# Stores of x between the stores of the tables, a fifth table buffer, and no joint of all engines ahead of the GLU

### What is the reference?

```python
h = rmsnorm(x, g_pre_mix) * (1.0 + scale_m) + shift_m      # scale, shift, gate = silu(c) @ w_ada + b_ada
u_a, v_a, u_b = split(h @ w_in)
y_a = chunk_mlp_mixer(u_a, v_a, ...)                       # 128x128 mixing over positions
y_b = s5_mixer(u_b, ...)                                   # S5 scan both ways, gelu, then
                                                           # y * sigmoid(y @ w_glu + b_glu)
mix = concat(rmsnorm(y_a, g_out_a), rmsnorm(y_b, g_out_b)) @ w_out
x = x + gate_m * rmsnorm(mix, g_post_mix)
h = rmsnorm(x, g_pre_ffn) * (1.0 + scale_f) + shift_f
x = x + gate_f * rmsnorm(square(relu(h @ w_ff1)) @ w_ff2, g_post_ffn)
```

### What does the change do?

In the prelude, SyncE stores two x tiles ahead of each of the tables 0 to 3, where it stored all eight ahead of table 0. TAB has five buffers. Tables 8 to 15 are all stored ahead of the loads of the last four x tiles, where four of them came behind those. GpSimd waits until the last x tile is loaded before it issues the first weight pieces of the slots. The strips, the copies act_cs and the quarters' squares change places in the orders of TensorE, ScalarE and VectorE. At the end of the main part the barrier is gone; pe_glu, dve_glu and pool_glu wait for what they need, and two of the loads of y for unit 1 are issued behind the last one of unit 0.

```diff
 TWO_PI = 2.0 * math.pi
-ENGINES = ("pe", "act", "dve", "pool", "sp")
 
...
 
-    def barrier(e, me):
-
-        mine = C("end_" + me)
-        mine.inc(e.drain())
-        for other in ENGINES:
-            if other != me:
-                e.wait_ge(C("end_" + other).sem, mine.n)
-
-
     A_G1 = A_HT + 8192
...
     TBK = [words(A_G1 + 1032 + i * 516, 516) for i in range(2)]
-    TAB = [words(A_G1 + 2064 + i * 1032, 1032).rearrange("p (g w n) -> p g w n", g=4, w=2) for i in range(4)]
+    NTAB = 5
+    TAB = [words(A_G1 + 2064 + i * 1032, 1032).rearrange("p (g w n) -> p g w n", g=4, w=2) for i in range(NTAB)]
     LAM = carve(A_HT, 192)
...
         xp = C("st_xpos", 16)
-        for gt in range(8):
-            e.wait_ge(dv.sem, dv["pos", gt])
-            xp.inc(e.dma_start(out=xpos_d[gt * 128:(gt + 1) * 128, :], in_=XS[gt]), gt)
+
+        def keep_x(t0, t1):
+            for gt in range(t0, t1):
+                e.wait_ge(dv.sem, dv["pos", gt])
+                xp.inc(e.dma_start(out=xpos_d[gt * 128:(gt + 1) * 128, :], in_=XS[gt]), gt)
 
...
             e.wait_ge(ac.sem, ac["cos", c])
-            C("st_tab%d" % (c % 4), 16).inc(e.dma_start(out=rec1_d[2 * c:2 * c + 2, :, 256:772].rearrange("g p w -> p g w"),
-                                                        in_=TAB[c % 4].rearrange("p (a g) w n -> p a (g w n)", a=2)), c)
+            C("st_tab%d" % (c % NTAB), 16).inc(e.dma_start(out=rec1_d[2 * c:2 * c + 2, :, 256:772].rearrange("g p w -> p g w"),
+                                                           in_=TAB[c % NTAB].rearrange("p (a g) w n -> p a (g w n)", a=2)), c)
 
         for c in range(8):
+            if c < 4:
+                keep_x(2 * c, 2 * c + 2)
             tables(c)
...
             xload(e, i)
-        for c in range(8, 12):
+        for c in range(8, 16):
             tables(c)
...
             xload(e, i)
-        for c in range(12, 16):
-            tables(c)
         for gt in range(8):
...
         ub.inc(e.dma_start(out=ub_d[0], in_=UBT.rearrange("p j u c -> p (j u c)")), 0)
-        for name in ("st_bt0", "st_bt1", "st_tab0", "st_tab1", "st_tab2", "st_tab3", "st_cs0", "st_cs1", "st_k0", "st_k1", "st_ub"):
+        for name in ("st_bt0", "st_bt1", "st_tab0", "st_tab1", "st_tab2", "st_tab3", "st_tab4", "st_cs0", "st_cs1", "st_k0", "st_k1", "st_ub"):
             c = C(name, 16)
...
                 done.inc(e.tensor_copy(out=dst[:, c * 16:c * 16 + 16].rearrange("p (g s) -> p g s", g=4),
-                                       in_=TAB[c % 4][:, :, w, 32:129:32]), ("tf", c))
+                                       in_=TAB[c % NTAB][:, :, w, 32:129:32]), ("tf", c))
+        xl = C("ld_xs7", 16)
+        e.wait_ge(xl.sem, xl[15])
         for i in range(32, len(psrc)):
...
         turn(1, 0, 16)
+        turn(2, 0, 8)
         strips(0)
-        turn(2, 0, 8)
+        turn(2, 8, 16)
         strips(1)
-        turn(2, 8, 16)
+        turn(3, 0, 8)
         strips(2)
-        turn(3, 0, 8)
+        turn(3, 8, 16)
         strips(3)
-        turn(3, 8, 16)
         return strips
...
             e.wait_ge(dv.sem, dv["tturn", c])
-            if c >= 4:
-                tab, po = C("st_tab%d" % (c % 4), 16), C("s_pool")
-                e.wait_ge(tab.sem, tab[c - 4])
-                e.wait_ge(po.sem, po["tf", c - 4])
-            tb = TAB[c % 4]
+            if c >= NTAB:
+                tab, po = C("st_tab%d" % (c % NTAB), 16), C("s_pool")
+                e.wait_ge(tab.sem, tab[c - NTAB])
+                e.wait_ge(po.sem, po["tf", c - NTAB])
+            tb = TAB[c % NTAB]
             done.inc(e.activation(out=tb[:, :, 1, :], in_=TBF[c % 2].rearrange("p (g n) -> p g n", g=4), func=AF.Sin, scale=-TWO_PI),
...
             squares(e, 8 + n)
-        act_cs(e, 0)
         start_root(e, 2)
...
             turned(e, 2, range(4 * n, 4 * n + 4))
+            if n == 1:
+                act_cs(e, 0)
+        act_cs(e, 1)
+        for n in range(4):
             squares(e, 12 + n)
-            if n == 1:
-                act_cs(e, 1)
-        act_cs(e, 2)
         start_root(e, 3)
         turned(e, 3, range(8))
+        act_cs(e, 2)
+        turned(e, 3, range(8, 16))
         act_cs(e, 3)
-        turned(e, 3, range(8, 16))
 
...
             if q in (0, 2) and k == 0:
-                for n in range(2 if q == 0 else 4):
-                    c = C("st_bt%d" % n if q == 0 else "st_tab%d" % n, 16)
-                    e.wait_ge(c.sem, c[6 + n if q == 0 else 12 + n])
+                for n in range(2 if q == 0 else NTAB):
+                    c = C("st_bt%d" % n if q == 0 else "st_tab%d" % ((11 + n) % NTAB), 16)
+                    e.wait_ge(c.sem, c[6 + n if q == 0 else 11 + n])
                 if q == 2:
...
                 e.wait_ge(done.sem, done.n)
-                if gt in (1, 3) and d == 0:
+                if gt in (0, 2) and d == 0:
                     start_rms(e, 2 + gt // 2, step)
...
             store_y(P)
-        for q in range(3):
-            yg_load(e, 1, q)
+        yg_load(e, 1, 0)
 
...
             sy = C("st_y2_%d" % k, 16)
-            e.wait_ge(sy.sem, sy.n)
+            e.wait_ge(sy.sem, sy[30 + k])
         for u in range(2):
             yg_load(e, u, 3)
+            if u == 0:
+                yg_load(e, 1, 1)
+                yg_load(e, 1, 2)
             if u == 0:
...
         for r, op in ((0, ALU.subtract), (1, ALU.add)):
+            if r == 0:
+                m_dv = C("m_dve")
+                e.wait_ge(m_dv.sem, m_dv["fs", 63])
             tt(t, F[:, :, 1 - r, :], s, ALU.mult)
...
         done, ac, dv = C("glu_pe"), C("glu_act"), C("glu_dve")
+        m_po, m_dv, m_ac = C("m_pool"), C("m_dve"), C("m_act")
+        e.wait_ge(m_po.sem, m_po["acc", 31])
+        e.wait_ge(m_dv.sem, m_dv["p", 63])
+        e.wait_ge(m_ac.sem, m_ac["y", 31, 1])
         for a in range(4):
...
         done, ac, pe_ = C("glu_dve"), C("glu_act"), C("glu_pe")
+        m_pe, m_po, m_ac = C("m_pe"), C("m_pool"), C("m_act")
+        e.wait_ge(m_pe.sem, m_pe["y", 31])
+        e.wait_ge(m_ac.sem, m_ac["y", 31, 1])
+        e.wait_ge(m_po.sem, m_po["acc", 31])
         done.inc(e.tensor_tensor(out=GCOL[0].rearrange("p (v k) -> p v k", v=2), in0=MODT[:, 32:48, :].rearrange("p k v -> p v k"),
...
         pe_main(e, strips)
-        barrier(e, "pe")
         pe_glu(e)
...
         act_main(e)
-        barrier(e, "act")
         act_glu(e)
...
         dve_main(e)
-        barrier(e, "dve")
         dve_glu(e)
...
         pool_main(e)
-        barrier(e, "pool")
         pool_glu(e)
...
         sp_main(e)
-        barrier(e, "sp")
         sp_glu(e)
```

### What does the profiler show before the change?

How to read it: one execution, slowest core, us unless ns; L and a number is a source line. 1 busy time by engine, 2 the same in 40 slices (tenths; PEclk the granted TensorE clock), 3 DMA queues, 4 the chain that set the end, 5 groups by cost and what they waited for, 6 DMA issues and landing times.

```text
span 3082.1 us, 43861 instructions; the slowest of 8 cores (3043.0 to 3082.1 us)
## 1 busy us (share of the span) xinstructions
PE 2692.1 (87%) x14636; PEld 1305.8 (42%) x14892; DVE 1747.8 (57%) x2658; ACT 752.8 (24%) x1384; POOL 544.1 (18%) x465
## 2 busy tenths in 40 slices
PE   1544999888476999999999999999699999999996
PEld 1344544444232444444444444444244444444442
DVE  6745477799767666234545545446334544545447
ACT  1355333333255444311010010003111001010013
POOL 1111022365533222100000000000410000000004
PEclk9986999999788999999999999999799999999998
DMA  9997788777647333555565555444864444444445
GB/s 220 168 265 182 154 170 180 154 164 145 147 108 151 137 123 123 118 88 93 86 105 87 93 86 92 73 83 83 225 131 82 73 78 79 72 83 70 81 69 191
DMA packets 185687, 378.47 MB, mean 123 GB/s; under 512 B 20656, under 2 KB 60400, under 8 KB 173568
## 3 DMA queue, kind: packets, MB, share of 16 engines
q0 software_dynamic: 105200, 207.63, 41.2%
q1 hardware_dynamic: 80272, 168.02, 17.3%
HBM read 508.18 MB, written 75.04 MB: 189 GB/s over the span
## 4 chain that ended last, share of the span: by engine, by line
PE 70%; DMA 11%; DVE 8%; issue 4%; POOL 3%; ACT 3%; SPq 1%; POOLq 1%; DVEq 0%; ACTq 0%
PE PS L1808 28%; PE PS L1833 26%; DMA SB<-w_ada 4%; PE PS L1737 3%; PE PS L1064 3%; DMA rec<-SB 3%; PE PS L1075 2%; PE PS L1083 1%; PE PS L1852 1%; DMA ys<-SB 1%; POOL SB L1702 1%; PE PS L571 1%; DVE SB L1295 1%; POOL SB L1719 1%; DMA SB<-ys 1%
## 5 line engine op out<-in xcount | busy, mean ns | idle before, releaser
L1808 PE MATMUL PS<-SB 128*128 128x512 bf16 x4010 | 883.7, 379 | 5.6 <-ACT SB L1964 1.0
L1833 PE MATMUL PS<-SB 128*128 128x512 bf16 x3763 | 839.0, 382 | 38.8 <-ACT SB L1928 32.8
L2064 DVE TENSOR_TENSOR SB<-PS,SB 128x512 f32<-128x512 f32 x928 | 636.0, 690 | 148.8 <-DVE SB L2064 92.5
L2050 DVE TENSOR_TENSOR SB<-SB 128x512 bf16<-128x512 f32 x256 | 186.9, 731 | 793.1 <-ACT SB L1964 793.1
L1808 PEld LDWEIGHTS PS<-SB 128*128 128x128 bf16 x4096 | 399.7, 98 | 482.5 <-issue 1.5
L1833 PEld LDWEIGHTS PS<-SB 128*128 128x128 bf16 x3840 | 377.2, 98 | 495.7 <-issue 48.3
L1964 ACT ACTIVATE SB<-PS 128x512 f32<-128x512 f32 x256 | 152.5, 597 | 1217.4 <-PE PS L1808 1169.8
L1605 POOL DMA_DIRECT2D SB<-w_ff x128 | 95.0, 742 | 1489.7 <-PE PS L1833 761.9
L1737 PE MATMUL PS<-SB 128*128 128x512 bf16 x1001 | 223.9, 382 | 11.0 <-ACT SB L1509 7.2
L1737 PEld LDWEIGHTS PS<-SB 128*128 128x128 bf16 x1024 | 100.7, 98 | 130.0 <-issue 14.4
L1083 PE MATMUL PS<-SB 128*128 128x512 bf16 x492 | 120.0, 393 | 16.8 <-DVE SB L1319 12.2
(11 more groups left out here) (202 smaller groups left out, 2355.6 us busy)
## 6 DMA issues: line engine op xcount, KB each, us to landing
SB<-w_ff POOLq DMA_DIRECT2D x128, 1024.0 KB, 8.4
SB<-w_ada POOLq DMA_DIRECT2D x80, 512.0 KB, 10.6
SB<-xp SPq DMA_DIRECT2D x16, 1024.0 KB, 6.3
ys<-SB SPq DMA_DIRECT2D x16, 1024.0 KB, 5.7
yp<-SB SPq DMA_DIRECT2D x15, 1024.0 KB, 4.5
SB<-rec SPq DMA_DIRECT2D x32, 386.0 KB, 4.9
rec<-SB SPq DMA_DIRECT2D x16, 516.0 KB, 21.1
SB<-xs SPq DMA_DIRECT2D x8, 1024.0 KB, 44.2
```

Of the source, the lines that this page charges most:

```text
L1808: mm = e.matmul(PS[(G * 8 + i) % 4][:, :], lhsT=wv[:, k, (cc % 2) * 128:(cc % 2 + 1) * 128], rhs=HTU[u][k][:, th * 512:(th + 1) * 512], st ...
L1833: mm = e.matmul(PS[4 + n % 4][:, :], lhsT=AT[G % 2][:, cc, t * 128:(t + 1) * 128], rhs=wv[:, cc, (nb % 2) * 512:(nb % 2 + 1) * 512], start ...
L2050: done.inc(e.tensor_tensor(out=AT[G % 2][:, cc, th * 512:(th + 1) * 512], in0=R, in1=R, op=ALU.mult), ("sq", G, i))
L2064: done.inc(e.tensor_tensor(out=fsl, in0=PS[bank][:, :], in1=fsl, op=ALU.add), ("f", G, n))
```

### How long did it take before?

| | before |
|---|---|
| time of the profiled execution | 3083.66 us |
| its span, slowest core | 3082.1 us (cores: 3043.0 to 3082.1) |
| PE busy | 2692.1 us, 87% |
| DVE busy | 1747.8 us, 57% |
| ACT busy | 752.8 us, 24% |
| POOL busy | 544.1 us, 18% |
| chain that ended last | PE 70%, DMA 11%, DVE 8%, issue 4% |
| HBM | 508.18 MB read, 75.04 MB written |

### What did the forecast say?

The prediction took the prelude as bound by ScalarE, and TensorE behind it, waiting for table stores in nearly full queues. Prelude 28 plus joint 9 made 37 us, and 3085.6 - 37 = 3048 us, range 3024 to 3070.

### Faster or slower?

Change in run time: -1.1%.

The kernel after takes 3048.02 us (median of four runs, 3044.77 to 3051.35), beside 3083.71 us for the kernel before (median of four runs, 3075.92 to 3480.2; 3081.79 without the last). The ratio is 0.9893, 95% interval 0.9868 to 0.9918: about 33 us faster, between 25 and 41. All ratios leave out slow executions such as that of 3480.2 us (where the cores are on record, those of one die or both were granted a lower clock); and as the kernel before itself had medians of 3079.5 to 3088.3 us in the three sets of runs behind the experiments, the times expected there are judged by the ratios. The profiled execution took 3051.35 us, its slowest core 3049.6 us (the cores 3028.8 to 3049.6).

The account below looks back on a forecast made before the run.

Parts of the forecast that it names:

- What bounds the prelude: Prelude: TensorE waits for ScalarE, ScalarE for table buffers whose stores haven't landed; queues nearly full, bytes unchanged at about 25 MB.
- the three waits: Prelude, chain of waits before the change: 30.82, 18.73 and 28.16 us for table stores, 77.7 us together; expected to shrink, not vanish.
- the second: Prelude, the wait of 18.73 us in the chain of waits: expected to halve.
- the third: Prelude, the wait of 28.16 us, its queue holding x loads and pieces ahead of the last tables: to lose some 20 us.
- the first item: Prelude, the wait of 30.82 us, first table store behind all eight x stores: to shrink to short ones of a few us each.
- The projection 28 us earlier: End of the prelude: the first matmul of the projection, at 317.18 us before, comes 28 us earlier.
- that the 28 us reach the joint whole: Projection to joint: the strips, one per slot, move with the projection's 28 us; nothing behind it eats the gain.
- the prelude's term: Prelude's share of the forecast gain: 28 us, from the earlier first matmul of the projection.
- The joint: Ahead of the GLU: without TensorE's 16.62 us idle for GpSimd's drain, 9 us gained, limited by y's stores and last load.
- The sum: Both places together: 28 + 9 = 37 us, and 3085.6 - 37 = 3048 us.
- The reason given for loss-free passage behind the joint: From the GLU on: TensorE busy nine tenths from the fourteenth of 40 slices; the GLU ahead is a chain moving as a whole.
- What could have made it slower: Late x loads and held pieces reach the projection 15 us later, joint gives nothing: 3100 us; slower by over 2% 0.02.

### Why was the prediction right, and where two of its sizes were off?

- **The main cause.** The change makes the kernel 33 us faster (ratio 0.9893, interval 0.9868 to 0.9918), by two parts that don't touch each other. The larger one is the order of transfers at the end of the prelude: the last four table stores go ahead of the last four x loads (4 MB), and GpSimd's first weight pieces are held until those loads are in. With these two things alone put back as they were, the projection started at 312.6 us on the mean of the cores, as in the kernel before (310.1; 288.6 after), and the ratio rose to 0.9951 (0.9929 to 0.9974), 18 us. ScalarE then waited 24.95 us for the last table stores, where the kernel after has no such wait. Of the two it is mainly the order of stores and loads that counts: it alone put back gave 0.9933 and a wait of 13.19 us, the pieces alone no longer held 0.9908 and no such wait. This order is needed, but isn't enough: given to the kernel before, with the pieces held, it brought the projection 13.0 of the 21.5 us earlier and the ratio to 0.9977. The smaller part is the joint: with it alone put back the ratio was 0.9934, 13 us, and TensorE idled 15.96 us there again.
- **What bounds the prelude: right.** The prediction read it as ScalarE, and behind it TensorE, waiting for table stores that full queues hold back, with the bytes unchanged. In windows of 20 us from 160 to 260 us the DMA engines' mean busy share (the view goes slightly above 1) was 1.05, 1.00, 0.64, 1.02 and 1.04 before, and 1.04, 1.03, 1.03, 0.85 and 0.88 after: full, but for one window before and the last two after. The Trainium skill, page "DMA: Bandwidth & Descriptors", section "Queues, rings and completion order", says that within a ring descriptors are consumed in order, and that an engine takes turns between its rings, a packet at a time. By that rule a table store stands behind the x loads issued before it from SyncE, while GpSimd's pieces share the engines with it. The traces agree: with the last x loads issued first the wait was 13.19 us, with GpSimd's pieces issued early as well 24.95 us, and with the pieces early alone there was none.
- **How the three waits would shrink: mixed.** Forecast were short waits in place of the first, half of the second, and 20 us off the third. On ScalarE the first (19.55 us) became 3.04, 3.95 and 6.25 us; the second went from 7.35 to only 5.05 us; the third, 17.45 us, went altogether. What the prediction didn't see is that the first item is worth little by itself: with the x stores in one go again ScalarE waited 16.98 us at once, 20.6 us in all for 18.3, and the ratio was 0.9892. The third decides what is kept: with it back, the third quarter's turn still started at 241.2 us (237.8 after, 252.9 before), but the projection at 312.6.
- **The projection 28 us earlier: met on the slowest cores, by luck.** The slowest core went from 317.18 to 288.85 us. But these are two different cores, and the mean of the cores gave 21.5 us: in the kernel before they start it between 296.3 and 318.0 us, after between 285.0 and 291.4.
- **The step that failed: that the 28 us reach the joint whole.** The strips (small products of the scan's matrices on TensorE, one group per slot) and the slots were said to move with the projection. By the scan's first matmul 19.7 us were left on the slowest cores (388.28 to 368.59) and 19.6 on the mean; at the scan's last 21.3 and 16.6. TensorE's wait there grew from 6.14 to 12.12 us, for the shuffled load of ub. That load follows the last strip stores in SyncE's queue, and the strips hang on VectorE's generation of the scan's matrices, which moved by 24 us and not by 28 (the last of them was issued for its store at 352.53 us before and 328.51 us after). From that store to the scan's first matmul it then took 40.1 us for 35.8, the other half of the 8.6 us lost; why isn't shown. So the prelude's term is 17 to 21 us and not 28. Whether the loss inside the scan on the mean, 3 us, has a cause isn't settled: that stretch took between 439.6 and 446.0 us in kernels that are the same there.
- **The joint: mechanism right, size too small.** It was forecast at 9 us, bounded by the landing of the stores of y and the last load of y behind them. That is what ends it: the stores landed at 822.9 us, the load 5.5 us later, the GLU started at 829.78. From the landing of the stores to the GLU it took 6.9 us, where the forecast implies nearly 10 (864.62 - 845.9 - 9), and the stores landed 15.2 us after the scan's last matmul, where 16.9 had been taken from the trace before. The joint gave 13.5 us on the slowest cores, 11 on the mean. It was read as a wait for GpSimd's drain. That was the last to end, at 845.40 us, but SyncE came to the joint at 842.9 us, so the drain alone accounts for only the last 2 to 3 of the 16.62 us that TensorE idled.
- **The sum.** 28 + 9 = 37 us was forecast; 33 us is the ratio's gain, and 33.8 us the difference of the medians 3081.79 and 3048.02. The prelude's term was 7 us too large and the joint's 4.5 too small (21.3 + 13.5 = 34.8 on the slowest cores), so they nearly cancel, which is luck; on the mean of the cores they were 16.6 and 11 us. It is luck too that the time came out at the 3048 us forecast: the sum started from 3085.6 us, 3.8 us above 3081.79, which hides the gain that was forecast too large. The reason given for loss-free passage behind the joint held: 34.8 us at the GLU are 34.4 at the output projection (944.60 to 910.23).
- **What could have made it slower** was that late x loads and held pieces delay the projection. The loads were issued 7 us later (226.43 to 233.63), the pieces 5.5 us later (246.70 to 252.17), and neither ScalarE's squares nor the projection waited for them.
- **What stays open.** The kernel before with the loads, stores and pieces reordered alone reached 0.9977 (0.9946 to 1.0008), with the engines' new orders too 0.9956 (0.9926 to 0.9985), and with the spread stores and fifth buffer as well 0.9934 (0.9911 to 0.9957). That the order of transfers is needed is shown; how the rest divides between the engines' orders, the spread and the fifth buffer is not, as each step is as small as the interval.

### What carries over to other kernels?

In a stretch where queues are full, spreading stores so that the first wait looks shorter may only move it, as here; look for the transfer that the next stage needs last, and keep loads that are needed later behind it. Then the weight pieces of the other queue cost nothing that shows here. An earlier start of a stage is not yet an earlier end: follow it to the next wait, which here took a quarter of it back. A joint of all engines costs what the slowest tails cost that the next stage doesn't need, and there can be more than one: here TensorE idled 16.62 us for a drain of GpSimd behind a 2 MB load, and SyncE with its stores and loads came only 2.5 us ahead of it. What its removal gives back is bounded by the next data that must land.

### What did the runs show of the hardware that was not expected?

- A drain of GpSimd right behind the issue of the 2 MB load of w_glu held the joint until 845.40 us, 20 us after the issue, though a TensorTensor of GpSimd ran meanwhile. The drain goes with the load's landing: on the 8 cores of the kernel before and the 8 of the kernel after with the joint put back, the load took 14.5 to 19.2 us from issue to landing and the drain 15.8 to 20.5 us, each time 1.3 us more. SyncE's drain, with its own loads of y just issued, took 0.09 to 0.13 us. In the kernel after, which has no drain there, the same issue at 803.86 us holds nobody.
- In the traces, 4 MB of x loads ahead of the table stores cost 5.6 us at the projection, 2 MB of pieces from GpSimd's queue none, and both together 24 us. This is one execution each, and the times of the same kernels (12, 5 and 18 us) don't show that more than a sum comes out.
- The cores start the projection within 21.7 us of each other before, and within 6.4 us after, so the slowest core gained more than the mean. What brings them together wasn't sought: in one execution each it was 7.3 us with the old order of loads and pieces, 17.5 us with the loads alone in the old order, 11.9 us with the x stores in one go and 11.6 us with four buffers.
